# A hybrid decoder layer on one core: expert weights cut into other pieces, key pages released earlier, modulation slabs moved between projection chunks

## The diff under test

**Stream.** The 24 slabs no longer stand ahead of everything. Twelve do (`AHEAD`), and two more follow each half of the first three projections (`BETWEEN`). A slab's four matmuls now write four groups of 32 partitions of one bank (bank 3) instead of one group of four banks, so a third is copied in one step of 512 columns and turned in four transposes. `PROJ` is now `Q_MB, K_MB, V_SB, V_MB, Q_SB, K_SB`. PE turns thirds 2 and 3 behind the second and fourth projection, and DVE adds their biases behind `nat[0]` and `nat[1]`.

**Keys.** `row_scores` replaces `pair_scores`: one chunk at a time, its four head pairs into the four groups of 32 partitions. A row of the scores now stands for (pair, sequence) instead of (sequence, pair); `pad_queries`, a constant and `copy_weights` follow suit, the last with four copies of 256 columns for one of 1024. A chunk counts as used once it is turned, not once it is multiplied.

**Experts.** `GU` now has all of gate (four chunks, each two rows of 1024 columns a partition, runs of 4 KB) and then all of up. In a large expert PE multiplies all eight chunks, turns the next expert's rows, and only then turns the first half of the hidden rows. `big_dve` handles gate under the up chunks, and up when its last chunk is used.

```diff
+        slabs = [(c, k) for c in range(3) for k in range(DT)]
+        AHEAD, BETWEEN = DT + DT // 2, 2
+        for c, k in slabs[:AHEAD]:
+            add_modulation(c, k)
...
+        for at, c in enumerate(PROJ):
+            for kh in range(2):
+                add_half(w_in, BW * c, kh)
...
+                n = AHEAD + BETWEEN * (2 * at + kh)
+                beside[at, kh] = slabs[n:n + BETWEEN]
+                for cc, k in beside[at, kh]:
+                    add_modulation(cc, k)
...
-                    for q in range(4):
-                        last = mm(PS[0:9, 4 - 4 * (c % 2) + q, :], sT[:, k, :], slot4(n)[:, q, :], k == 0, k == DT - 1)
-                    last.then_inc(used, 1)
...
+                for q in range(4):
+                    last = mm(PS[32 * q:32 * q + 9, 3, :], sT[:, k, :], slot4(n)[:, q, :], k == 0, k == DT - 1)
+                last.then_inc(used, 1)
...
                     for p in range(PAIRS):
                         last = T.transpose(PS[:, key_bank(tp), p * P:(p + 1) * P], slot4(chunk)[:, pg, p * P:(p + 1) * P], ident)
+                        if hh in (1, 2) and pg == 0 and p == 0:
+                            last.then_inc(used, 1)
                     last.then_inc(kt_fill, 1)
...
+            def row_scores(gi, hh):
...
+                    pe.wait_ge(s, 2 * (8 * gi + hh + 1))
                 for p in range(PAIRS):
...
+                    last = mm(PS[32 * p:32 * p + 32, 2 + hf, :], QP[:, 4 * g + b, p, :], KT(hh)[:, p, :], b == 0, b == 3)
+                    if hh < 6 and p == 0:
+                        last.then_inc(used, 1)
...
-                for hh in range(0, 8, 2):
+                for hh in range(8):
                     if hh < 6:
                         turn_keys(gi, hh + 2)
-                        turn_keys(gi, hh + 3)
-                    pair_scores(gi, hh)
+                    row_scores(gi, hh)
...
             def big_pe(it, after):
                 for j in range(8):
-                    if j == 5 and after:
+                    if j == 4 and after:
                         pe.wait_ge(info_ready, it + 2)
-                    if j == 7:
-                        turn_hidden(it, 0, False)
                     gu_big(it, j)
+                if after:
+                    turn_rows(it + 1, SMALL[it + 1])
+                turn_hidden(it, 0, False)
                 pe.wait_ge(ht_ready, 2 * it + 1)
                 pe.wait_ge(y_scaled, it + 1)
                 down_big(it, 0)
                 down_big(it, 1)
                 turn_hidden(it, 1, False)
-                if after:
-                    turn_rows(it + 1, SMALL[it + 1])
                 pe.wait_ge(ht_ready, 2 * it + 2)
...
+            def big_dve(it, ordered):
...
+                dve.wait_ge(chunks_used, it * EXP_CHUNKS + 8)
+                for h in range(2):
+                    up, half = (g1, u1)[h], slice(512 * h, 512 * h + 512)
+                    ordered(6 + 2 * h, TT(up, PS[:, 2 + h, :], bb[:, FF + 512 * h:FF + 512 * h + 512], ALU.add))
...
+                    ordered(7 + 2 * h, TS(up, up, LIMIT, -LIMIT, ALU.min, ALU.max))
+                    STT(hb[:, half], up, 1.0, hb[:, half], ALU.add, ALU.mult).then_inc(hb_ready, 1)
```

More of the change, by code:

```diff
@@ L436, in await_chunk @@
                 eng.wait_ge(paged[n % SLOTS], lands[n][1])
-        MOD_END = [DT * (c + 1) for c in range(3)]
-        PROJ_END = [MOD_END[-1] + 2 * (c + 1) for c in range(6)]
         OUT_END = [BRANCH_END[-1] + 2 * (c + 1) for c in range(2)]
@@ L724, in mix_highs, with copy_modulation @@
                     act.activation(mix_part(h)[0], raw_half(h), ACT.Copy).then_inc(mix_high, 1)
-            for c in range(3):
-                if c == 2:
-                    act.wait_ge(h_ready, 1)
-                    act.activation(hP[0], hT[:, :, :], ACT.Copy).then_inc(hp_high, 1)
-                    mix_highs(0, 2)
+            def copy_modulation(c):
                 act.wait_ge(used, MOD_END[c])
@@ L835, in copy_weights @@
                     act.wait_ge(pt_fill, gi)
-                act.activation(c3(AT[:, 0:PAGES, :].rearrange("p a b -> p (a b)"), 512), PS[:, 5:7, :], ACT.Copy)
-                act.activation(AT[0:NSM, PAGES, :], PS[0:NSM, 7, 0:P], ACT.Copy).then_inc(aw_copy, 1)
+                for b in range(4):
+                    act.activation(AT[:, 0:PAGES, :].rearrange("x g (b p r) -> x g b p r", b=4, p=PAIRS)[:, :, b],
+                                   PS[:, 5:7, :].rearrange("x c (g p b r) -> x (c g) b p r", p=PAIRS, b=4, r=2 * NNEW)[:, :, b],
+                                   ACT.Copy)
+                act.activation(AT[0:NSM, PAGES, :].rearrange("x (b p r) -> x b p r", b=4, p=PAIRS),
+                               PS[0:NSM, 7, 0:P].rearrange("x (p b r) -> x b p r", p=PAIRS, b=4), ACT.Copy).then_inc(aw_copy, 1)
             def copy_product(gi):
@@ L1047, in _, with modulation @@
                 V.tensor_copy(xT[:, 4 * q:4 * q + 4, a:a + m], c3(PS[:, n + 2, :], P)[:, :, 0:m]).then_inc(set_copy, 1)
-            def modulation(c, bank):
+            def modulation(c):
                 dve.wait_ge(mod_fill, c + 1)
                 part = slice(16 * c, 16 * c + 16)
-                chain(TT(modT[:, part, :], c3(PS[:, bank, 0:16 * 9], 9),
-                         badaT[:, part].unsqueeze(2).to_broadcast([P, 16, 9]), ALU.add))
+                chain(TT(modT[:, part, :].rearrange("p (q m) r -> p q m r", q=4),
+                         PS[:, 7, :].rearrange("p (m q r) -> p q m r", m=4, q=4)[:, :, :, 0:9],
+                         c3(badaT[:, part], 4).unsqueeze(3).to_broadcast([P, 4, 4, 9]), ALU.add))
                 dve.sem_inc(mod_ready, 1)
@@ L1066, in norm @@
                 if k == 0:
-                    modulation(0, 4)
+                    modulation(0)
                     scaled_gain(0)
@@ L1122, in _ @@
                 dve.sem_inc(nat_ready, 1)
+                modulation(1 + r)
+            scaled_gain(1)
             def zview(j):
@@ L1399, in glu_last @@
[L1399 to L1410 removed]
+            LK = 10
@@ L1559, in turned, with natural @@
                 return n0 + kts // 4
-            def natural(n0, bank):
+            def natural(bank, between):
                 xh, xl = hP
@@ L1571, in natural @@
                     last.then_inc(used if q % 2 else halves_used, 1)
-                return n0 + 2
+                    if q % 2:
+                        for c, k in between[q // 2]:
+                            modulation(c, k)
             pe.wait_ge(hp_low, 1)
-            n = 3 * DT
             for at, c in enumerate(PROJ):
@@ L1578, in _ @@
                     pe.wait_ge(proj_free, at - 1)
-                if at == 1:
+                if at == 4:
                     pe.wait_ge(mod_ready, 3)
-                n = turned(n, hP, proj_bank(at), DT) if c in (Q_SB, K_SB) else natural(n, proj_bank(at))
+                if c in (Q_SB, K_SB):
+                    assert not beside[at, 0] and not beside[at, 1]
+                    turned(0, hP, proj_bank(at), DT)
+                else:
+                    natural(proj_bank(at), (beside[at, 0], beside[at, 1]))
+                if at in (1, 3):
+                    turn_modulation((at + 1) // 2)
             pe.wait_ge(proj_free, 6)
@@ L1806, in gu_big @@
             def gu_big(it, j):
-                h, kh, gu = GU[j]
+                gu, kq = GU[j]
                 pe.wait_ge(expert_in[j], 16 * (it + 1))
-                w = c3(wide[:, j, :], 512)
-                for k in range(4 * kh, 4 * kh + 4):
-                    last = mm(PS[:, 2 * h + gu, :], XT[:, k, :], w[:, k % 4, :], k == 0, k == DT - 1)
+                w = c3(wide[:, j, :], FF)
+                for k in range(2 * kq, 2 * kq + 2):
+                    for h in range(2):
+                        last = mm(PS[:, 2 * gu + h, :], XT[:, k, :], w[:, k % 2, 512 * h:512 * h + 512], k == 0, k == DT - 1)
                 last.then_inc(chunks_used, 1)
@@ L1874, in small_pe @@
                 bias_small(it)
-                for j in range(0, 8, 2):
+                for j in range(8):
                     gu_small(it, j)
```

167 lines of the change are left out of this document (80 added, 87 removed).

## What the kernel has to compute

```python
sh1, sc1, ga1, sh2, sc2, ga2 = split(silu(c) @ w_ada + b_ada, 6)        # 9 rows of c, w_ada 1024 x 6144
h = rms_norm(x, g1) * (1 + sc1) + sh1
q_sb, k_sb, v_sb, q_mb, k_mb, v_mb, g_sb, g_mb = split(h @ w_in)        # six of 512 columns, two of 1024
q_mb, k_mb = rope(rms_norm(q_mb)), rope(rms_norm(k_mb))
o_sb = stick_breaking(q_sb, [past k, k_sb], [past v, v_sb])             # 1024 past keys in 8 pages a sequence
o_mb = moba(q_mb, [past k, k_mb], [past v, v_mb])                       # top 3 blocks of 256 keys, softmax
x = x + ga1 * ((sigmoid(g_sb) * (o_sb @ w_br_sb) + sigmoid(g_mb) * (o_mb @ w_br_mb)) @ w_out)
h2 = rms_norm(x, g2) * (1 + sc2) + sh2
for e in the 32 experts, over the tokens whose top 4 hold e:
    g, u = split(h2 @ w_gu[e] + b_gu[e])                                # w_gu[e] 1024 x 2048
    y += gate * (((clip(u, -7, 7) + 1) * min(g, 7) * sigmoid(1.702 * min(g, 7))) @ w_down[e] + b_down[e])
x = x + ga2 * y
```

## Baseline

| | |
|---|---|
| median of 3 runs | 1843.49 us (1843.08 to 1843.88) |
| the profiled execution | 1841.95 us |
| its span, first to last instruction | 1840.3 us |
| modulation and norm, to the first projection | 0 to 110.9 us |
| projections and first transposes, to the first key page | 110.9 to 224.2 us |
| pages: scores, prompt attention, values | 224.2 to about 560 us |
| gates, branches, output, routing | 560 to 732.5 us |
| the 32 experts | 732.5 to 1797.7 us |
| last sums and stores | 1797.7 to 1840.3 us |

### Its profile

The page is one execution under the profiler, slowest core; times in us unless marked ns, Lnnn a source line. Parts: engine busy times, 40 slices in busy tenths (PEclk is TensorE's granted clock), DMA queues, the critical chain, the costliest instruction groups (busy, mean ns, idle before and its releaser), DMA issues.

```text
span 1840.3 us, 18997 instructions
## 1 busy us (share of the span) xinstructions
PE 1594.0 (87%) x6899; PEld 775.9 (42%) x6899; DVE 426.9 (23%) x771; ACT 303.5 (16%) x486; POOL 305.4 (17%) x289
## 2 busy tenths in 40 slices
PE   7997966766788974999999999998989999989973
PEld 2257644343437974443433433433424324324321
DVE  1227322324331226211111111211111112111016
ACT  1123322323233421001001000100100100101001
POOL 0045421312112741000001001000000000000003
PEclk9999977888989986999999999989999989999996
DMA  8854353737467444789999999999999999999983
GB/s 273 276 180 138 118 184 118 264 124 251 166 212 262 157 162 172 262 298 368 392 381 392 396 391 390 395 386 393 391 389 394 391 389 393 387 392 390 391 345 134
DMA packets 225825, 546.90 MB, mean 297 GB/s; under 512 B 15503, under 2 KB 15583, under 8 KB 222338
## 3 DMA queue, kind: packets, MB, share of 16 engines
q1 hardware_dynamic: 207392, 496.93, 73.7%
q0 software_dynamic: 17440, 45.73, 6.9%
q10 hardware_dynamic: 898, 3.01, 0.4%
HBM read 542.19 MB, written 15.47 MB: 303 GB/s over the span
## 4 chain that ended last, share of the span: by engine, by line
PE 67%; SPq 10%; DVE 9%; DMA 9%; issue 3%; ACT 2%; POOL 0%; ACTq 0%; POOLq 0%; DVEq 0%
PE PS L1480 60%; SPq L503 8%; DMA wide<-in_w_gu 5%; PE PS L1640 4%; SPq L506 1%; DMA ring<-in_cache_mb_k 1%; PE PS L1803 1%; DVE arena L1422 1%; DMA ring<-in_cache_sb_k 1%; DVE arena L1421 1%; DVE arena L1117 1%; DMA arena<-in_x_sample 1%; DVE arena L1116 0%; DMA ring<-in_w_in 0%; PE PS L1616 0%
## 5 line engine op out<-in xcount | busy, mean ns | idle before, releaser
L1480 PE MATMUL PS<-wide,arena 128*64 128x512 f32 (+1 forms) x3072 | 899.2, 618 | 35.9 <-DMA wide<-in_w_gu 33.9
L1480 PEld LDWEIGHTS PS<-wide,arena 128*64 128x64 f32 (+1 forms) x3072 | 327.6, 157 | 572.5 <-issue 568.4
L647 POOL DMA_INDIRECT choice_rows<-arena,rows_of x32 | 32.6, 1020 | 779.5 <-ACT arena L978 348.9
L580 POOL TENSOR_TENSOR WL<-ring,WL 128x1024 fp32r<-128x1024 f32 x48 | 117.4, 2457 | 179.6 <-ACT WL L724 179.5
L1640 PE MATMUL PS<-cst,ring 128*128 128x128 f32 x512 | 83.1, 338 | 60.5 <-issue 43.1
L1480 PE MATMUL PS<-WH,WL 128*128 128x288 f32 x768 | 107.9, 302 | 7.9 <-DVEq L1265 5.4
L1480 PEld LDWEIGHTS PS<-WH,WL 128*128 128x128 f32 x768 | 106.5, 194 | 11.7 <-DVEq L1265 5.7
L1640 PEld LDWEIGHTS PS<-cst,ring 128*128 128x128 f32 x512 | 78.6, 180 | 71.2 <-issue 60.4
L1480 PE MATMUL PS<-ring,small 128*9 128x512 f32 x192 | 82.9, 592 | 0.8 <-DVEq L1055 0.5
L1480 PE MATMUL PS<-WL,WH 128*128 128x512 f32 (+1 forms) x288 | 71.2, 410 | 10.2 <-POOL WL L580 10.2
L724 ACT ACTIVATE WL<-ring 128x1024 fp32r<-128x1024 f32 x56 | 58.6, 1056 | 123.8 <-PE PS L1480 79.2
(11 more groups left out here) (268 smaller groups left out, 1172.6 us busy)
## 6 DMA issues: line engine op xcount, KB each, us to landing
wide<-in_w_gu SPq DMA_DIRECT2D x256, 1024.0 KB, 14.9
wide<-in_w_down SPq DMA_DIRECT2D x128, 1024.0 KB, 15.3
ring<-in_w_ada SPq DMA_DIRECT2D x24, 1024.0 KB, 4.9
ring<-in_w_in SPq DMA_DIRECT2D x20, 1024.0 KB, 5.1
ring<-in_cache_sb_k SPq DMA_DIRECT2D x32, 256.0 KB, 3.5
ring<-in_cache_sb_k POOLq DMA_DIRECT2D x32, 256.0 KB, 4.3
ring<-in_cache_sb_v SPq DMA_DIRECT2D x32, 256.0 KB, 3.6
ring<-in_cache_sb_v POOLq DMA_DIRECT2D x32, 256.0 KB, 4.5
```

Of the source, the lines that this page charges most:

```text
L580: pool.tensor_tensor(low, raw_half(h), high.bitcast(F32), ALU.subtract).then_inc(mix_low, 1)
L647: pool.indirect_dma_start(Y4.rearrange("t (h n) -> (t h) n", h=n), bass.IndirectOffsetOnAxis(ap=rows_of[:, at, 0:1], axis=0), yb[:, 0:D // ...
L1480: return T.matmul(out, lhsT, rhs, start=start, stop=stop, skip_group_check=True)
```

## A guess before measuring

PE bounds the kernel up to 110.9 us, waits bound it from 224 us, and in the experts PE and DMA are both close to their limit. -46 - 66 + 4 = -108 on 1841.95 us gave 1734 us, own range 1712 to 1758.

## Timing with the edit

Run time went down by 6.3%.

The changed kernel takes 1726.03 us in the median of four runs (1724.04 to 1735.07), the kernel before 1843.46: a ratio of 0.9372, with a 95% interval of 0.9338 to 0.9407. The profiled execution took 1727.97 us with a span of 1726.3, which is 114.0 less than the span before.

| stage | before | after | difference | forecast |
|---|---|---|---|---|
| to the first projection | 110.9 | 55.98 | | |
| projections, to the first key page | 113.3 | 133.88 | | |
| both together | 224.2 | 189.86 | -34.3 | -46 |
| pages, gates, output, routing | 508.3 | 418.76 | -89.5 | -66 |
| experts | 1065.2 | 1076.37 | +11.2 | +4 |

The account below looks back on a forecast made before the run.

Parts of the forecast that it names:

- Four at once, 0.9 us a slab: Modulation slabs: a slab's four matmuls run side by side in four column groups, 0.9 us a slab instead of 3.45.
- Rival 1: Slabs and scores: column groups go only two at once, slabs take 1.8 us, scores keep 58; 1774 us, chance 0.17.
- The rest of the projections: Projections after the first, ending at 172 us instead of 217.9; modulation and projections together -46 us, bounds -30 and -57.
- 138 us to the fifth: Projections: from the first at 57 us, four natural projections and the slabs between them bring PE to the fifth at 138.
- rival 5: Projections: something in their new order holds PE as long as before, so 15 us gained instead of 46; 1765, chance 0.08.
- Key pages: Key transposes and scores: earlier slot release and four column groups give -66 us, bounds -35 and -85.
- I take two thirds of 103: Key pages: of at most 103 us that could go (53 + 21 + 29), 68 were taken, feed and use being close.
- Rival 2: Key pages: their feed stays the limit, a chunk costs 3.7 us instead of 2.9, 26 more; 1760 us, chance 0.13.
- Experts: Expert stage: 34 us of chunk waits go, 29 of bare waits and 9 of clock come; +4 us, bounds -15 and +30.
- The clock term of 9: Large experts: PE's clock may fall over the new gaps, 1 us added for each of nine, 9 in all.
- Rival 3: Experts gain: clock does not fall, gaps partly hidden, chunks early, -15 instead of +4, page waits vanish further; 1710, chance 0.13.
- rival 4: Large experts: clock falls to 1.2 GHz through all 32 down records, 17.5 us more for each; 1853 us, chance 0.02.

Follow-up runs that it names:

- the group-by-group run: Changed kernel with the two slabs between projection halves multiplied column group by column group instead of slab by slab; 1728.72 us, ratio 0.9398.
- The earlier square roots: Changed kernel with ACT making the square roots of the two MoBA projections one step earlier in its list; 1715.16 us, ratio 0.9325.
- the run with the later broadcast: Changed kernel with POOL spreading a large expert's bias row only after DVE has made the hidden rows of the expert before; 1715.25 us, ratio 0.931.

## Afterwards

### Why the prediction was right, step by step

**Slabs.** "Four at once, 0.9 us a slab" was right: 0.95. The page "TensorE: Matmul & The Clock Gate" of the Trainium skill (Part 3, The mechanism) has matmuls start and end strictly in program order; the group-by-group run does not agree, with 1.93 us where that order gives 5.6 (theory B). "TensorEngine Tiling (Array Packing)" of the Trainium skill, Key Properties, says that tiles of the array operate independently, and that agrees with it. Rival 1 is out.

**First projection** at 57: it was 55.98. The thirteenth chunk and ACT's list came as counted (47.7 us, and 4.0 for its two steps). The 3 us added for PE's clock were not needed in this chain; DVE's low part took 4.18 us instead of 2.56, so the sum is near partly by luck.

**The rest of the projections** is the step that was sized too favourably, -34 instead of -46. "138 us to the fifth" left out that PE waits for POOL's low parts at the start of the second, third and fourth projection (2.36, 2.39 and 1.68 us) and that two first halves ran at a low clock: 11.40 us at 0.73 and 10.16 at 0.83 instead of 8.60 at 1.00. The fourth ended at 146.7. Then "ten microseconds may be waited" for DVE's chain came out as 8.56, but from there and not from 138: the chain had stood still for 18.10 us behind ACT's first square root, which stood behind the second projection's copy, and went on at 107.19 where the prediction had 99; from there it took 49 us as counted. The earlier square roots showed this. The wait also cost 2.5 us of clock in the last two projections. This is a hold-up of the kind that rival 5 names, of 12 us instead of 31.

**Key pages**, -89 instead of -66, past the step's own bound of -85. The list of what could go (53 of waits, 21 of slow stretches, 29 of scores) was right: 44.6, 17.0 and 27.6 went (the last with the new keys'). The step that failed is "I take two thirds of 103". It held the feed for too close to the use; but a chunk was used every 2.9 us, and in that rhythm transposes waited only 1.2 us, in the first group. One more page was waited for, 2.3 us in the last group. What stayed, 15.9 us, was mostly the wait of the next group for ACT's and DVE's passes, as named. Rival 2 is out.

**Experts**, +11 instead of +4. The waits for chunks went (33.9), and the bare waits came: 14.0 + 12.4 = 26.4, where 29 had been counted and 2.0 had been there before. The clock term of 9 came out as 12.0 (PE's busy time, 1012.4 to 1024.4 us), but not for the reason given: in the run with the later broadcast 9.4 of it went, with the gaps still there. What the prediction did not see is POOL's broadcast over DVE's step, whose wait grew by 9.0 (16.6 to 25.6). So -33.9 + 24.4 + 12.0 + 9.0 = +11.5, against +11.2 measured. In that run's profiled execution, where the broadcast is out of the way, the part is a gain of 7, and about the same in the run with the earlier square roots (1057.5 us), where the two met only once. That the sign came out as forecast is therefore luck. Rival 3 spoke of a gain, twice as large (-15), and gave the right reason in part (the clock does not fall at the gaps alone); rival 4 was far off: a large expert grew by 4.9 us, not by 16.2.

The profiled execution came out 6 us under the forecast, since the errors of the parts (+12, -23, +7, and -1 at the end) had both signs; that the sum is so near is luck.

### What to carry to other kernels

A slot should come free when its data have been read, not when the result has been used: that alone gave 64 us, and it and the finer order of use gave the same thing twice over, so their gains don't add. When transfers get faster, look for what their waits had hidden: here 34 us of waits gave way to 45 us of waits on DVE and ACT and of the low clock that came with them. An order in which each engine's step lies under another's matmuls made the most of the 4 KB runs (28 us against 2 KB). A wait that moves makes other things meet: price the engines that share something at the new places too, not only at the old ones.

### What the runs showed of the hardware

Column groups of the array run ahead of one another even where the program lists two matmuls of one group first: 16 records in 1.93 us, 0.12 us each, against 0.43 in single file.

While POOL broadcasts a bias row, a DVE step with two operands in SBUF (`arena`) that starts after it takes 1.93 us instead of 0.42 and ends 0.14 us behind the broadcast (1149.17 and 1149.03). "SBUF — State Buffer" of the Trainium skill (Who interferes with whom) says that a DVE instruction with two SBUF inputs contends with a GpSimd instruction that reads SBUF, and that the later one is blocked; the trace agrees.

The same gaps of 1.60, 0.69 and 0.69 us come with 1.66 us of low clock in the changed kernel's six large experts that follow on a wait of 1.5 to 2.3 us, and with none in six of the last seven once that wait was gone. What decides in the exceptions is open.

With gate and up in runs of 2 KB the experts' chunks load at 390 GB/s, in runs of 4 KB at 409, with 16 DMA engines busy in both (share 1.03 to 1.04). `w_down` has runs of 4 KB in both, so the 390 is a mixture.
